# Convolution inputs and q with float32 weights as the stationary operand, and the banded attention in two halves

### Which function is being tuned?

```python
# layer 0, mixer
z = rmsnorm(x, norm_mix[0]) @ even_w_in                    # (512, 1024) @ (1024, 3072)
q, fz, iv, g, ga, gg = split(z)                            # 512 columns each
u = ga * sigmoid(gg)                                       # conformer_conv
y = depthwise_conv(u, conv_w, 31 taps, causal) + conv_b    # then layernorm, silu
qc = q * 128 ** -0.5                                       # hgrn2_mixer: scores of q against decayed keys
# layer 1, mixer: banded attention, 16 query heads of 64 on 4 key heads, own chunk and the one before
s = q @ k.T * 64 ** -0.5 - slopes * dist
p = exp(s - m) / (sum(exp(s - m)) + exp(sink - m))         # m = max(max(s), sink)
x = x + (p @ v) @ w_o + b_o
```

### Which lines change?

It has two parts.

**Start.** `ga` and `gg` become whole units, used by a new function `turned`: each 128x128 block of float32 weights is stationary, and the tokens move: 158 of them (the last 128 and the 30 ahead, `TAIL`) for `ga` and `gg`, 128 for `q`. The results come out channel-major, so the six groups of transposes of `u` and `q` go, and so do the splits of `ga` and `gg`. Tokens are now columns, so the row scale becomes a row: GpSimd multiplies the identity by the root column, TensorE spreads it with two matmuls against ones, and VectorE copies it (`root_row`) and multiplies it in as it takes the products. The results are taken by VectorE, behind its part of the gate chain. GpSimd computes `x_tail` ahead of the second pair of roots.

**Banded attention.** QKVk moves ahead of QKVq1; the attention of pairs 0 to 3 (keys_over, softmax, values_over) runs beside QKVq1, that of pairs 4 to 7 beside the first unit of SO0; the exponential's table is loaded early by a one-column activation; the spread row moves ahead of QKVk.

```diff
-    c("ga gg", "aa")
-    c("q g XQ00 XQ01", "a")
+    c("ga gg", "vv")
+    c("q", "v")
+    c("g XQ00 XQ01", "a")
...
-WHOLE = ("q", "g", "EO0", "EO1")
+WHOLE = ("ga", "gg", "q", "g", "EO0", "EO1")
...
+            def turned(name, i, channel_tiles, tokens, width):
+                ch, at, bank, tiles = begin(name, i, None)
+                for c_at, c in enumerate(channel_tiles):
+                    for u, n, k in tiles:
+                        if c_at == n == 0:
+                            wait_landed(pe, u)
+                        mm = nc.tensor.matmul(bank[:, c_at * width:(c_at + 1) * width], home(u)[:, n, c * P:c * P + P],
+                                              tokens(k), start=k == 0, stop=k == KT - 1)
...
-            gemm("ga", 0, x_group(2))
-            gemm("ga", 1, x_group(3))
-            gemm("gg", 0, x_group(2))
-            gemm("gg", 1, x_group(3))
             pe.wait_ge(s("own_ready"), 1)
-            direct("q", 0, own_tokens, fold=False)
+            for i in range(2):
+                turned("ga", i, (2 * i, 2 * i + 1), tail_tokens, TAIL)
+            pe.wait_ge(s("ones_ready"), 1)
+            pe.wait_ge(s("root_diagonal"), 1)
+            nc.tensor.matmul(aux_ps[0][:, 0:PAD], ones[:, :], root_diagonal[:, 0, P - PAD:P], start=True, stop=True)
+            nc.tensor.matmul(aux_ps[0][:, PAD:TAIL], ones[:, :], root_diagonal[:, 1], start=True,
+                             stop=True).then_inc(s("root_ps"), 1)
+            for i in range(2):
+                turned("gg", i, (2 * i, 2 * i + 1), tail_tokens, TAIL)
+            turned("q", 0, range(HEADS), own_tokens, P)
             gemm("iv", 0, x_group(0))
...
# VectorE, in the gate chain
             tt(logf, every, row_over_groups(lb), ALU.subtract).then_inc(s("gate_diff"), 1)
             step(tt(every, every, row_over_groups(lb), ALU.max))
+            dve.wait_ge(s("root_ps"), 1)
+            step(nc.vector.tensor_copy(root_row, aux_ps[0][:, 0:TAIL]))
             lo_through("iv", 0)
             settle()
+            tail_scaled(u_t, "ga")
+            lo_through("iv")
             dve.wait_ge(s("gate_scalar"), 2)
             tt(logf, logf, every, ALU.add).then_inc(s("logf_ready"), 1)
-            lo_through("iv")
-            conv_unit(0)
-            conv_unit(1)
+            tail_scaled(conv_gates, "gg")
+            stt(q_t, by_head(wait_done(dve, "q")[:, :]), 2.0 * P ** -0.5, root_over(HEADS, PAD, TAIL), ALU.mult,
+                ALU.mult).then_inc(taken_by["v"], 1)
...
# TensorE, banded attention
                 direct("QKVq0", 0, query_rows, halves("a_ready", 4))
                 pe.wait_ge(s("rows_taken"), 2)
                 fold_squares(3)
+                spread_row(2)
+                direct("QKVk", 0, both, units=(0,), fold=False)
                 pe.wait_ge(s("m_whole"), 1)
                 memory_turn(0)
-                direct("QKVq1", 0, query_rows)
+                pe.wait_ge(s("rows_taken"), 3)
+                query_turn(0)
+                direct("QKVk", 0, both, units=(1,), fold=False)
                 memory_turn(1)
...
+                direct("QKVq1", 0, query_rows, units=(0,))
...
+                keys_over(0)
+                direct("QKVq1", 0, query_rows, units=(1,))
+                pe.wait_ge(s("ss_taken"), 1)
+                memory_turn(2)
+                query_turn(1)
                 pe.wait_ge(s("sq_turned"), 2)
+                keys_over(1)
                 memory_turn(3)
+                prob_turn(0)
                 pe.wait_ge(s("memory_taken"), 4)
+                values_over(0)
+                direct("SO0", 0, own_rows, halves("swa_ready"), units=(0,))
+                prob_turn(1)
+                values_over(1)
+                direct("SO0", 0, own_rows, halves("swa_ready"), units=(1,))
...
# ScalarE, ahead of the copy of the turned keys
+                act.wait_ge(s("ones_ready"), 1)
+                nc.scalar.activation(ss_sum[:, 0:1], ones[:, 0:1], ACT.Exp)
...
# GpSimd
             pool.wait_ge(s("xt_lo_ready"), KT)
-            tt(x_own, xt_raw[:, :, OWN * P:SEQ], tile_columns(V_MIX, KT, P), ALU.mult).then_inc(s("own_ready"), 1)
+            tt(x_tail, xt_raw[:, :, SEQ - TAIL:SEQ], tile_columns(V_MIX, KT, TAIL), ALU.mult).then_inc(s("own_ready"), 1)
+            token_roots(0)
+            token_roots(1)
```

More of the change, by code:

```diff
@@ L158, in plan_pieces @@
     run("QKVq0")
-    run("QKVq1")
     run("QKVk", 0, (0,))
     run("QKVk", 0, (1,))
-    run("SO0")
+    run("QKVq1", 0, (0,))
+    run("QKVq1", 0, (1,))
+    run("SO0", 0, (0,))
+    run("SO0", 0, (1,))
     run("SO1", 0, (0,))
@@ L354, in trunk_kernel @@
         o_mix = carve(3 * N, N)
[L355 to L358, removed]
+        lb_rows = carve(6144, 3, N)
+        b_t, k_t, qe_t, q_t, state, score = (carve(6144 + n * N, HEADS, P) for n in range(6))
+        conv_gates = carve(6144 + 4 * N, CT, TAIL)
+        root_row = carve(6144 + 4 * N + CT * TAIL, TAIL)
+        u_t = carve(6144 + 6 * N, CT, TAIL)
+        x_tail = carve(6144 + 6 * N + CT * TAIL, KT, TAIL)
         gate_row, conv_mix = carve(6144 + 8 * N, N), carve(6144 + 9 * N, N)
@@ L735, in _ @@
             mm.then_inc(s("kt_ps"), 1)
[L736 to L741, removed]
             decay(0, 1)
@@ L1086, in window_attention @@
                 mm.then_inc(s("sk_ps"), 1)
-                pe.wait_ge(s("memory_taken"), 3)
+                direct("QKVq1", 0, query_rows, units=(0,))
+                pe.wait_ge(s("memory_taken"), 2)
                 pe.wait_ge(s("sk_turned"), 1)
-                pe.wait_ge(s("sq_turned"), 2)
[L1090 to L1096, removed]
@@ L1107, in window_attention @@
-                pe.wait_ge(s("sp_turned"), 2)
-                for j in range(PAIRS):
-                    for b in range(2):
-                        r = slice(CHUNK * b, CHUNK * b + CHUNK)
-                        kv = 2 * (j // 4) + b
-                        mm = nc.tensor.matmul(aux_ps[2][r, j * CHUNK:(j + 1) * CHUNK],
-                                              s_kv[:, 256 + kv * C_HD:256 + (kv + 1) * C_HD], s_pt[:, j, r],
-                                              start=True, stop=True)
@@ L1614, in mem_lo, with root_over, tail_scaled @@
                 ins.then_inc(s("mem_lo_ready"), 1)
-            def conv_unit(i):
-                wait_taken(dve, "gg", i)
-                stt(u_tok[:, i], u_tok[:, i], 1.0, u_half[:, i], ALU.add, ALU.mult).then_inc(s("u_ready"), 1)
+            def root_over(tiles, first, end):
+                return root_row[:, first:end].unsqueeze(1).to_broadcast([P, tiles, end - first])
+            def tail_scaled(dst, name):
+                for i in range(2):
+                    bank = wait_done(dve, name, i)
+                    tt(dst[:, 2 * i:2 * i + 2], bank[:, 0:2 * TAIL].rearrange("p (c t) -> p c t", t=TAIL),
+                       root_over(2, 0, TAIL), ALU.mult).then_inc(taken_by["v"], 1)
             every = scratch[:, :, :]
@@ L1873, in window_attention, with queries @@
                 dve.wait_ge(s("fold_root"), 1)
-                for half in range(2):
+                def queries(half):
                     bank = wait_done(dve, f"QKVq{half}")
@@ L1877, in window_attention, with window_max @@
                         ALU.add).then_inc(taken_by["v"], 1)
[L1878 to L1882 removed]
+                def window_max(half):
                     j = slice(4 * half, 4 * half + 4)
@@ L1893, in window_attention, with window_probs @@
                     ts(ss_max[:, j], ss_max[:, j], -1.0, None, ALU.mult).then_inc(s("ss_max"), 1)
-                for half in range(2):
+                def window_probs(half):
                     j = slice(4 * half, 4 * half + 4)
@@ L2006, in _, with token_roots @@
             settle()
-            for half in range(2):
+            def token_roots(half):
                 c = slice(2 * half, 2 * half + 2)
```

157 lines of the change are left out of this document (81 added, 76 removed).

### What does the profiler show before the change?

The page is one execution under the profiler, slowest core; times in us unless marked ns, Lnnn a source line. Parts: engine busy times, 40 slices in busy tenths (PEclk is TensorE's granted clock), DMA queues, the critical chain, the costliest instruction groups (busy, mean ns, idle before and its releaser), DMA issues.

```text
span 487.3 us, 7598 instructions; the slowest of 8 cores (482.2 to 487.3 us)
## 1 busy us (share of the span) xinstructions
PE 446.3 (92%) x2599; PEld 328.3 (67%) x2599; DVE 260.1 (53%) x386; ACT 226.8 (47%) x327; POOL 26.2 (5%) x29
## 2 busy tenths in 40 slices
PE   0999799999989999999999999997599999999993
PEld 0888558669987478887888888663354585666662
DVE  1736869999987285588999989303110101101001
ACT  3657497563424357558977867212402321211100
POOL 0002000321201000000000100001000000000000
PEclk9999899999999999999999999997599999999998
DMA  6999927007999999898999858999999979999992
GB/s 181 342 332 344 330 102 259 8 0 202 293 330 320 353 337 341 317 315 287 306 328 344 308 172 245 325 340 348 348 344 348 330 227 311 330 341 344 349 342 73
DMA packets 21685, 138.83 MB, mean 285 GB/s; under 512 B 2440, under 2 KB 3208, under 8 KB 5904
## 3 DMA queue, kind: packets, MB, share of 16 engines
q1 hardware_dynamic: 21648, 138.34, 85.0%
HBM read 138.07 MB, written 0.26 MB: 284 GB/s over the span
## 4 chain that ended last, share of the span: by engine, by line
PE 75%; DMA 8%; DVE 5%; issue 5%; ACT 5%; SPq 1%; POOL 0%; DVEq 0%; ACTq 0%; POOLq 0%
PE gemm_ps L625 14%; PE gemm_ps L606 12%; PE gemm_ps L608 12%; PE gemm_ps L607 11%; DMA w_raw<-in_stream 6%; PE gemm_ps L629 6%; PE aux_ps L561 5%; PE aux_ps L966 2%; PE gemm_ps L643 2%; PE aux_ps L931 1%; PE aux_ps L765 1%; PE gemm_ps L602 1%; DMA xt_raw<-in_x_feat 1%; PE gemm_ps L601 1%; PE gemm_ps L603 1%
## 5 line engine op out<-in xcount | busy, mean ns | idle before, releaser
L453 DVE TENSOR_TENSOR w_lo<-w_raw,w_hi 128x2048 fp32r<-128x2048 f32 (+2 forms) x36 | 74.7, 2079 | 23.4 <-ACT w_hi L444 22.2
L444 ACT ACTIVATE w_hi<-w_raw 128x2048 fp32r<-128x2048 f32 (+2 forms) x36 | 62.7, 1746 | 6.4 <-PE gemm_ps L608 4.7
L453 DVE TENSOR_TENSOR w_lo<-w_extra,w_hi 128x2048 fp32r<-128x2048 f32 (+1 forms) x25 | 57.2, 2289 | 7.3 <-ACT w_hi L444 7.2
L606 PE MATMUL gemm_ps<-w_hi,xt_hi 128*128 128x512 f32 x96 | 40.8, 425 | 15.8 <-DVE w_lo L453 15.8
L606 PE MATMUL gemm_ps<-w_hi,a_hi 128*128 128x512 f32 x120 | 48.7, 405 | 0.3 <-DVE a_lo L1774 0.3
L444 ACT ACTIVATE w_hi<-w_extra 128x2048 fp32r<-128x2048 f32 (+1 forms) x25 | 46.7, 1882 | 3.0 <-PE gemm_ps L608 2.9
L608 PE MATMUL gemm_ps<-w_hi,a_lo 128*128 128x512 f32 x120 | 47.0, 392 | 0.0
L607 PE MATMUL gemm_ps<-w_lo,a_hi 128*128 128x512 f32 x120 | 46.8, 390 | 0.0
L607 PE MATMUL gemm_ps<-w_lo,xt_hi 128*128 128x512 f32 x96 | 38.9, 405 | 0.0
L608 PE MATMUL gemm_ps<-w_hi,xt_lo 128*128 128x512 f32 x96 | 38.8, 404 | 0.0
L1658 DVE SCALAR_TENSOR_TENSOR conv_y<-arena,vec,conv_y 128x128 f32<-128x128 f32 x120 | 33.6, 352 | 0.0
(11 more groups left out here) (233 smaller groups left out, 763.4 us busy)
## 6 DMA issues: line engine op xcount, KB each, us to landing
w_raw<-in_stream SPq DMA_DIRECT2D x60, 1024.0 KB, 12.6
w_extra<-in_stream SPq DMA_DIRECT2D x36, 1024.0 KB, 11.2
w_pairs<-in_stream SPq DMA_DIRECT2D x24, 1024.0 KB, 18.6
w_raw<-in_stream SPq DMA_DIRECT2D x5, 512.0 KB, 10.7
arena<-in_x_tok SPq DMA_DIRECT2D x2, 1024.0 KB, 17.0
xt_raw<-in_x_feat SPq DMA_DIRECT2D x3, 512.0 KB, 10.8
mem_tok<-in_mem SPq DMA_DIRECT2D x1, 1024.0 KB, 17.7
w_extra<-in_stream SPq DMA_DIRECT2D x2, 512.0 KB, 20.1
```

What stands on the lines that cost most here:

```text
L444: nc.scalar.activation(w_hi[:, pair, 0:kt], home(u)[:, 0:kt], ACT.Copy).then_inc(w_hi_ready, 1)
L453: nc.vector.tensor_tensor(w_lo[:, pair, 0:kt], home(u)[:, 0:kt], w_hi[:, pair, 0:kt].bitcast(F32), ALU.subtract).then_inc(w_lo_ready, 1)
L606: nc.tensor.matmul(o, hi(k), w_hi[:, slot, n], start=first, stop=False)
```

### How fast was the old version?

| | us |
|---|---|
| runs | 506.73, 490.18, 489.18; median 490.18 |
| the profiled execution, slowest core | 488.81 |
| its span (first to last instruction, core 6) | 487.3 |
| spans of its cores | 482.2 to 487.3 |
| TensorE busy in the span | 446.3 (92%) |
| VectorE busy | 260.1 (53%) |
| ScalarE busy | 226.8 (47%) |
| mean rate of the transfers over the span | 285 GB/s |

### Faster or slower?

Faster: a run takes 0.88% less time than it did.

The median went from 489.01 to 484.75 us (10 runs each); the ratio is 0.9912 [0.9893, 0.9931], that is 4.3 us less. The forecast was 483.2, or 6.9 less: the right side and inside the range, with a gain that was 2.6 us too large. That the absolute number missed by only 1.5 us is in part luck: it was counted down from 490.18, and the median before is 489.01. The profiled execution took 483.86, its span is 482.3. Some executions have one die at a lower granted clock for their whole length; ratios leave these out, and a run that had too few others has no ratio.

The account below looks back on a forecast made before the run. TensorE was taken to set the stream's restart at product g, and the stream to bound the last 70 us. 3.0 + 3.9 = 6.9 off 488.81 gives 481.9; median forecast 483.2, range 478.5 to 488.0.

Parts of the forecast that it names:

- The walk: Start, step by step: gg ends at 53.9, the chain reaches VectorE at 47.6, q starts near 59.9 after waiting 6.0.
- The rival that loads don't hide: ga, gg and q: each weight load adds 0.190 to its record, making the kernel 20.8 us slower, 511; chance 0.03.
- The rival of narrow passes at half clock: ga, gg and q run at half clock, making the kernel 11.8 us slower, 502; chance 0.05.
- Part one: The new start, ga, gg and q with moving tokens: gains 3.0 us, ends 1.0 and 5.2.
- The charge for the clock: Start, behind the new wait ahead of q: 4.4 us at half clock after 59.9, charged as 2.2 us.
- The walk at full clock: Banded attention, step by step with old durations: SO0 ends at 347.1, 9.4 us early.
- the 3.0 held back for half clock: Banded attention: up to 3.0 us charged for small tiles lowering the clock, leaving 6.4 to 9.4 early.
- the 9.4: Banded attention: TensorE's gain at full clock, before any charge for half clock.
- So part two gives 3.9: Banded attention: only the stream's 3.9 us hole at 395 to 405 us arrives as gain; ends 0 and 5.2.
- the stream caps the gain: From 295 us on the transfers are full except the hole; gain beyond 3.9 us becomes longer waits for the last units.
- So the stream restarts at a point that TensorE sets, and what TensorE gains ahead of g moves everything behind it, transfers too.: Transfers stop at 85 to 110 us until product g; gains ahead of g were claimed to move everything behind.

Follow-up runs that it names:

- e8: Changed kernel plus 28 matmuls of 512 columns, results unread, filling TensorE's wait between gg and q; 482.48 us, ratio to before 0.9888.
- e9: New start with the banded attention of the kernel before; no ratio, as cores 4 to 7 had a clock of 0.91 to 0.92.
- e5: Changed kernel with only the first half of each FO10 and FO11 unit transferred, TensorE's work unchanged; ratio to before 0.9772, from two executions.
- e6: Kernel before the change with only the first half of each FO10 and FO11 unit transferred; ratio to before 0.9947.
- e10: Start of the kernel before with the new banded attention; 486.35 us, ratio to before 0.9932.
- e12: Changed kernel with ga taken ahead of the gate chain, and SyncE's transfers waiting for iv's last product instead of g; 479.89 us, ratio to before 0.9799.
- e2: Start of the kernel before with the new banded attention, on a chip with a lower granted clock; 502.47 us, ratio to before 0.9883.

### Why was the prediction right, and where it was off?

**The start.** The walk held in its order, with most sizes within about 1 us. A record of 158 columns was forecast at 0.134 and is 0.1347. On core 0 gg ends at 53.4 (forecast 53.9), the chain reaches VectorE at 47.64 (47.6), and q starts at 60.4 (59.9), behind a wait of 7.03 (6.0) that VectorE's take ends. iv0's transfer landed at 51.8, not 49 (8.4 us instead of the 5 allowed), and stayed hidden. Product g ends at 108.2 (the next group starts at 108.37), not 107.

The rival that loads don't hide is out: each 0.1347 record has a 128x128 load of its own beside it (190 ns), in spite of full rows. The rule of the Trainium skill (TensorE: Matmul & The Clock Gate, part 3, what overlaps and what doesn't) that only a load for another row group overlaps would have made it some 0.32 by the prediction's working; the trace disagrees here too. The rival of narrow passes at half clock is out by the same spacing.

Part one was put at 3.0 and is 2.1 in the mean, counted from fz's end. The agreement on core 0 at 47.64 is partly luck: there fz ended at 35.5 instead of 36.2 to 36.4, and the chain took as much longer. From fz's end to q's start it is 24.4 in the mean (23.8 to 25.3), where the walk has 59.9 - 36.3 = 23.6. That is the mis-sized term of part one, 0.8: the chain starts 0.4 late and its steps to q take 12.8 on every core, not 12.3. The charge for the clock held: "With 4.4 us at half clock after 59.9 I charge 2.2", and q takes 9.5 in the mean (8.9 to 10.2) where e8 has 7.30 at full clock, 2.2 more, though 2.9 on core 0. e8 shows that this is the clock (7.30 to 7.38 on seven cores when the wait is filled), and e9 that the gain of the start does arrive.

**The attention.** The stretch was forecast 6.4 to 9.4 shorter and is 7.0 shorter in the mean. The walk at full clock had 32.4 from QKVq0 to SO0's end (314.71 to 347.1); it is 32.6 on six cores and 33.8 on two, so of the 3.0 held back for half clock little was needed. But 41.8 of before, from which the 9.4 was taken, was core 6; the other cores had 38.3 to 41.6. The table load is out of the way as described.

"So part two gives 3.9" is the second mis-sized term. That the stream caps the gain, and by what, was right: the hole closed, the waits at the end grew from 2.0 to 5.5 us in the mean, and e5 and e6 show that TensorE's own gain is 8.6 of which 4.3 come back as waits. The size was read on one core. The same stretch of before on core 3 and on core 7:

```profile
395.00:405.00 10.00, 9.68 (x87) 5.94 (x83) 1.27 (x3) 1.28 (x4) 0.00 (x0) 1.00 0.93 340
395.00:405.00 10.00, 9.66 (x87) 6.44 (x86) 0.85 (x2) 1.40 (x4) 0.00 (x0) 1.00 0.58 204
```

By core the share is 0.67, 0.83, 0.82, 0.93, 0.64, 0.90, 0.61 and 0.58, so the hole is 0.7 to 4.2 us, 2.5 in the mean; 3.9 is core 6, the core of the profile shown. What arrived fits this: alone the attention moved the last eight records by 2.4 us (e10; 3.3 in the time), and in the whole change the distance from QKVq0 to them fell by 2.9 in the mean, 2.4 on core 0 with its hole of 3.3, 5.1 on core 6. Waits at the end also cost some half clock behind them where they are long (1.4 and 1.7 us on core 1 of e10).

Together the two parts are 2.1 + 2.9 = 5.0 in the means of the profiled executions, 0.9 and 1.0 under the forecast's terms. The measured 4.3 has an interval of 0.9 to either side; how much of the last 0.7 is the spread between cores, whose slowest sets the time, stays open.

**A sentence that was wrong.** "So the stream restarts at a point that TensorE sets, and what TensorE gains ahead of g moves everything behind it, transfers too." The restart is at g, but it carries nothing: e12 moved it by 6 us without effect. What carries the early gain is then the order of TensorE and VectorE itself; the stream catches up, has its buffers full somewhere from 275 to 295 and is held there by their use. Only from 295 on does it set the end. The number did not hang on this, since both readings pass the early gain on.

**What it missed.** The prediction saw that VectorE frees ga's bank behind its chain and priced the wait as part of the change. It did not ask whether VectorE would have room ahead of the chain. In the earlier trace rows it is only 0.21 us there, but in the changed kernel, with splits gone from ScalarE and VectorE, VectorE waits 1.38 us there on every core, enough for takes of 1.3. Using it is worth 4.4 us, as much as the change itself.

### What carries over to other kernels?

When a product becomes shorter, look at who takes its result and what stands ahead of that in the taker's queue: here four moved lines were worth as much as the whole change. The wait ahead of q cost its length and then 2.2 us of half clock behind it; the filler matmuls gave back the second, not the first. Where a stream runs full to the end, find the last point at which it stands with full buffers: here gains ahead of that arrived, gains behind it arrived only as far as they filled holes, and the rest showed as waits ahead of the last units. Read such a hole on every core, not on the profiled one alone: here it was 0.7 to 4.2 us. And count a stage from the end of the one before it, since the cores were up to 3.6 us apart before the changed stage began.

### What did the runs show of the hardware?

- A wait of about the same length cost different cores different amounts: behind 6.0 to 7.5 us, q took from 8.89 to 10.22 us. The length of the wait does not order them (7.47 us: 8.89; 7.03 us: 10.22; 6.00 us: 9.78), and in e8 a wait of 2.07 was followed by 9.01, though the engine had been busy until it.
- On a chip whose granted clock was 0.89 to 0.95 the new attention brought 0.9883, on one at 0.99 only 0.9932: in e2 the transfers ran at 335 to 341 GB/s from 405 to 475 us whatever the core's clock (0.905 to 0.954), and the four slowest cores hardly waited for them at the end, so the slower engine kept more of its own gain.
- Stationary float32 blocks with narrow moving tiles kept full speed down to 128 columns: q's 64 records took 7.30 us in all, 0.110 each, when the clock did not fall, each with a load of its own.
